# The 2 MB weight loads of a two-layer decoder step, laid out in DRAM as four blocks of 512 KB

## What was changed

Each load is cut into blocks of `BLOCK` = 1024 columns. In DRAM a load is now its blocks one after another, and in a block the 128 partitions follow one another with rows of 4 KB and 512 unused bytes. A 2 MB load has four such blocks; the loads of 512 and 256 KB have one, and lie as before. The destination in the ring slot, the number of loads, their order, their waits and their semaphores are the same. The unused bytes of a 2 MB load grow from 64 KB to 256 KB. The host lays out `stream` to match.

```diff
+BLOCK = 2 * HALF
+
+def block_cols(lo, hi):
+    return min(hi - lo, BLOCK)
+
+DRAM_AT = [sum(P * (hi - lo) // block_cols(lo, hi) * (block_cols(lo, hi) + GAP) for lo, hi in zip(CUTS[:n], CUTS[1:]))
+           for n in range(len(CUTS))]
...
-                at = place(lo)
-                first = P * (lo + GAP * CUTS.index(lo))
-                rows_of = a["stream"][first:first + P * (hi - lo + GAP)].rearrange("(p n) -> p n", p=P)
-                return sp.dma_start(w[:, at:at + hi - lo], rows_of[:, 0:hi - lo])
+                at, n = place(lo), block_cols(lo, hi)
+                first = DRAM_AT[CUTS.index(lo)]
+                blocks = a["stream"][first:first + P * (hi - lo) // n * (n + GAP)].rearrange("(b p n) -> p b n", p=P, n=n + GAP)
+                return sp.dma_start(w[:, at:at + hi - lo].rearrange("p (b n) -> p b n", n=n), blocks[:, :, 0:n])
...
-    "stream": (P * (CUTS[-1] + GAP * (len(CUTS) - 1)),),
+    "stream": (DRAM_AT[-1],),
...
-        "stream": np.concatenate([np.pad(columns[:, lo:hi], ((0, 0), (0, GAP))).reshape(-1) for lo, hi in zip(CUTS, CUTS[1:])]),
+        "stream": np.concatenate([np.pad(columns[:, lo:hi].reshape(P, -1, block_cols(lo, hi)).transpose(1, 0, 2),
+                                         ((0, 0), (0, 0), (0, GAP))).reshape(-1) for lo, hi in zip(CUTS, CUTS[1:])]),
```

## What the kernel has to compute

```python
for l in range(DEPTH):                       # 2 layers
    x = x + 0.5 * swiglu(rmsnorm(x, norm_g[l, 0]), ffn_w_in[l, 0], ffn_w_out[l, 0])
    h = rmsnorm(x, norm_g[l, 1])
    m = conv_heads_mixer(h, ...) if l % 2 == 0 else pool_mixer(h, ...)
    x = x + m
    x = x + 0.5 * swiglu(rmsnorm(x, norm_g[l, 2]), ffn_w_in[l, 1], ffn_w_out[l, 1])
y = rmsnorm(x, final_norm_g)
```

## Baseline

| | us |
|---|---|
| median of 3 runs | 471.18 |
| lowest and highest | 471.09, 471.32 |
| the profiled execution, its own time | 469.23 |
| its span on the slowest core (core 6) | 467.2 |
| spans of the eight cores | 464.8 to 467.2 |

### Its profile

One profiled execution on the slowest core, in us unless ns is written; L12 is line 12 of the kernel. 1 busy time (PEld: TensorE's weight loads), 2 busy tenths in 40 slices (PEclk: granted clock), 3 DMA queues, 4 the chain that ended last, 5 costly groups with the idle time before them and its releaser, 6 DMA issues.

```text
span 467.2 us, 5887 instructions; the slowest of 8 cores (464.8 to 467.2 us)
## 1 busy us (share of the span) xinstructions
PE 366.8 (79%) x2340; PEld 188.8 (40%) x2340; DVE 62.2 (13%) x199; ACT 68.4 (15%) x187; POOL 15.0 (3%) x26
## 2 busy tenths in 40 slices
PE   2978989999996699999767768565867695756885
PEld 2722326899992353333222222222322431213552
DVE  1300101111158921000000100000001300000001
ACT  2100101200085342011110010000200110000201
POOL 1000000000024400000000000000000000000000
PEclk9999999999998859999989999999898899999899
DMA  7999999999999999999999999999999999999994
GB/s 218 319 340 342 342 342 341 351 341 341 344 344 347 339 347 339 338 327 356 344 346 341 346 345 345 345 342 349 342 346 346 327 328 348 339 349 338 338 327 173
DMA packets 13394, 156.13 MB, mean 334 GB/s; under 512 B 1532, under 2 KB 2172, under 8 KB 4408
## 3 DMA queue, kind: packets, MB, share of 16 engines
q1 hardware_dynamic: 12860, 154.95, 97.0%
q10 hardware_dynamic: 508, 0.80, 0.7%
HBM read 154.85 MB, written 0.91 MB: 333 GB/s over the span
## 4 chain that ended last, share of the span: by engine, by line
DMA 49%; PE 29%; SPq 9%; issue 4%; DVE 3%; ACT 2%; another core or an unknown queue 2%; DVEq 0%; ACTq 0%
DMA w_sb<-stream 49%; PE psum L736 15%; SPq L383 9%; PE psum L708 8%; ACT hidden_room_sb L545 2%; PE psum L681 1%; DVE taps_sum_sb L1058 1%; PE psum L656 1%; PE psum L814 1%; DVE taps_sum_sb L1053 0%; PE psum L907 0%; PE psum L917 0%; PE psum L805 0%; PE psum L800 0%
## 5 line engine op out<-in xcount | busy, mean ns | idle before, releaser
L736 PE MATMUL psum<-w_sb,norm_room_sb 128*64 128x512 f32 (+2 forms) x640 | 141.9, 588 | 45.7 <-DMA w_sb<-stream 40.1
L736 PEld LDWEIGHTS psum<-w_sb,norm_room_sb 128*64 128x64 f32 x640 | 49.4, 145 | 128.8 <-issue 125.0
L681 PE MATMUL psum<-w_sb,norm_room_sb 128*32 128x512 f32 (+1 forms) x576 | 53.6, 522 | 7.5 <-DMA w_sb<-stream 7.4
L736 PE MATMUL psum<-w_sb,hidden_room_sb 128*64 128x512 f32 x176 | 45.0, 655 | 14.4 <-DMA w_sb<-stream 14.4
L708 PE MATMUL psum<-hidden_room_sb,w_sb 128*128 128x96 f32 x352 | 39.7, 275 | 0.0
L708 PEld LDWEIGHTS psum<-hidden_room_sb,w_sb 128*128 128x128 f32 x352 | 39.5, 192 | 0.4 <-issue 0.4
L681 PEld LDWEIGHTS psum<-w_sb,norm_room_sb 128*32 128x32 f32 x576 | 20.7, 110 | 39.1 <-issue 36.4
L736 PEld LDWEIGHTS psum<-w_sb,hidden_room_sb 128*64 128x64 f32 x176 | 14.7, 150 | 42.7 <-issue 42.7
L1120 DVE SCALAR_TENSOR_TENSOR w_sb<-psum,r_sb,norm_room_sb 128x512 f32<-128x512 f32 (+1 forms) x9 | 6.4, 707 | 160.2 <-PE psum L736 125.0
L889 PE MATMUL psum<-w_sb,hidden_room_sb 128*64 128x256 f32 x168 | 20.3, 383 | 4.3 <-DMA w_sb<-stream 4.2
L656 PE MATMUL psum<-x_room_sb,w_sb 128*128 128x96 f32 x96 | 13.3, 301 | 9.4 <-DVE x_room_sb L945 8.9
(11 more groups left out here) (104 smaller groups left out, 144.3 us busy)
## 6 DMA issues: line engine op xcount, KB each, us to landing
w_sb<-stream SPq DMA_DIRECT2D x70, 2048.0 KB, 48.8
w_sb<-stream SPq DMA_DIRECT2D x13, 512.0 KB, 30.9
w_sb<-stream SPq DMA_DIRECT2D x2, 256.0 KB, 16.5
x_gains_sb<-x_gains ACTq DMA_DIRECT2D x1, 404.0 KB, 7.3
new_c<-h_c_sb SPq DMA_DIRECT2D x1, 256.0 KB
new_a<-ext_a_sb SPq DMA_DIRECT2D x1, 220.0 KB
par_sb<-par ACTq DMA_DIRECT2D x1, 192.0 KB, 13.6
y<-w_sb SPq DMA_DIRECT2D x1, 160.0 KB
```

The lines of the kernel that those rows point to most:

```text
L681: mm = pe.matmul(psum[s * GROUP:(s + 1) * GROUP, EARLY_BANK[t] + g, 0:2 * width], xn[:, k, g * GROUP:(g + 1) * GROUP], weights(c, at + 2 * ...
L736: mm = pe.matmul(psum[half_rows(h), b, 0:rhs[h].shape[-1]], lhs[h], rhs[h], start=start, stop=stop)
```

## Expected

The prediction took the stream of weights to bound the kernel. It added 11 us for the smaller pieces and nothing for the issue side to 471.2 us, giving 482 us, with a range of 467 to 498.

## Timing with the edit

Slower: a run takes 3.4% more time than it did.

| | before, us | changed, us |
|---|---|---|
| median of 4 runs each | 471.13 | 487.73 |
| lowest and highest | 470.76, 471.32 | 486.63, 487.93 |
| the profiled execution, its own time | 469.23 | 487.93 |
| its span on the slowest core | 467.2 | 486.0 |

The changed kernel is slower: its time is 1.0345 of the time before, with a 95% interval of 1.0326 to 1.0364, or 16.6 us more. The two profiled executions lie somewhat further apart, by 18.7 us.

A forecast was written before the change was run, and what follows sets the result against it.

The forecast's parts named there:

- the stream of weights bounds the kernel: Whole span: load queue busy 97%, about 345 GB/s per core; a slower stream moves the end almost by its own difference.
- the nearest measurement: Closing 512 KB pieces, 443 to 451 us: cores 1 and 3 move 327 and 326 GB/s at DMA share 1.00.
- at most 27 us: Seventy 2 MB loads: at 327 instead of 348 GB/s, 147 MB take 449 instead of 422 us.
- the discount on these 27 us: Seventy 2 MB loads: somewhat under half, 11 us, counted, since closing pieces have four completions per 2 MB, changed loads one.
- a queue full of pieces would cost nothing: Issue side, sync engine: with four times the pieces the queue fills sooner, but the engines stay fed; nothing added.
- the queue to be full after about two loads: Sync engine's queue: with four times the pieces per load, full after about two loads, an estimated 12 us of work.
- the queue is full by rows: Near the end, a 128-row issue holds the sync engine about 5 us, once 8.10 us; read as a row limit.
- The way to the other side: DRAM reads: four blocks side by side spread better, stream gains 1.5%, about 6 us, giving 465 us; faster by over 0.2%: 0.20.

## Looking back

### Why the prediction had the direction right and the size too small

The main cause of the 16.6 us: cutting each 2 MB load into 512 pieces of 4 KB instead of 128 of 16 KB adds 6 to 8 ns for each further piece (8.1 ns by the 4 KB pieces, 5.9 ns by pieces of 8 KB) in DMA engines that have no idle time. The rate of a core fell from 343 to 332 GB/s, and 146.8 MB at those rates take 428.0 and 442.2 us, 14.2 us more. Most of what is left is the end of the stream, where the 16 engines finish further apart: about 4 us. (Both figures are from the two profiled executions, which lie 18.7 us apart.) With the same 4 KB pieces laid next to one another instead of in blocks the kernel took 487.1 us, so the blocks are not the cause (the kernel before took 469.9 us beside that run); with pieces of 8 KB it took 475.6 us, about a third of the way from 469.9 us, as the third of the added pieces asks; with pieces of 16 KB spread over the same larger stretch of DRAM it took 469.7 us. Where in the path of a piece the 6 to 8 ns arise, and whether they belong to the piece or to the break in DRAM behind it, no run shows.

Point by point:

- The prediction said that the stream of weights bounds the kernel and that its end moves by about what the stream gains or loses. That held: the last load landed 18.2 us later (mean of the eight cores), of which 14.2 us are the rate and about 4 us the end of the stream, and the two profiled executions lie 18.7 us apart.
- It took the 512 KB loads that close the stream, with their rows of 4 KB, as the nearest measurement, and read 327 against 348 GB/s, at most 27 us. The place to look was right, the size was not: the 348 came from windows of 20 us. Over 400 us the rate before is 343, and that of the changed kernel is 332. The closing loads of the kernel before took 197 to 200 ns per 4 KB piece (cores 1 and 6, 445 to 455 us), and the pieces of the changed loads 196 ns. Four of the former against one piece of 16 KB (760.9 ns) are 28 to 41 ns more, or 16 to 23 us over the 70 loads, so the trace of before held a closer upper bound than the rates of short windows.
- The step that failed is the discount on these 27 us. The prediction took "somewhat under half, 11 us" of the 27, because the closing loads have four completions per 2 MB where the changed loads keep one, and an unknown part of their slowness might be that. The trace of before could have settled it: the 4-byte packet that reports an engine's share of a load takes 9 ns, so three more per 2 MB are 27 ns, beside an added 3 x 8 pieces per engine at 8.1 ns, which are 195 ns. Nearly all of the closing loads' slowness belonged to the pieces. The term said 11 us and measured 14.2 us. That it came so near is partly luck: the 27 us were too large and the discount was too large, and the two errors pulled against each other. With the 12% that those 27 of 222 ns support, the same 27 us would have given 24 us.
- The prediction had no term for the end. The 16 DMA engines drift apart further with 4 KB pieces: the last was 7.4 us behind the mean of the sixteen, 2.7 us before. Over the last microseconds of the stream that costs 3.4 to 4.2 us by the DMA share of two cores. The drift is larger with more pieces (3.4 us with 8 KB pieces; 3.0 us with 16 KB pieces and at most five loads in flight), but their number is not all of it: with 4 KB pieces laid side by side it was 9.8 us. What makes one engine fall behind the others was not tried, and no run took the drift away by itself.
- It said that a queue full of pieces would cost nothing, and that was so: limited to five loads in flight, the kernel with 16 KB pieces took 469.8 us against 469.9 us. It expected the queue to be full after about two loads. From issue to landing fewer than five were in flight (30.1 us at 6.3 us each); counted in pieces still to be fetched when an issue of the sync engine ended, it was 3.5 loads near the start and 2.2 to 2.8 loads near 435 us (cores 1 and 6), so the estimate was low early and nearly right late. Its reading that the queue is full by rows is borne out in kind only: an issue that was held for over 3 us ended with 1075 to 1167 rows still to be fetched before the change, and those of the 2 MB loads with 1122 to 1795 pieces after it, so no one number is the limit.
- The way to the other side, a gain of 1.5% from blocks that spread the reads better, did not show. With 4 KB pieces the DMA engines took 785.3 ns per 16 KB in blocks and 788.3 ns without them, 0.4% apart, and the two kernels' times (487.7 and 487.1 us, from two series of runs) don't differ by more than their runs do.

The chain of waits is misleading here. Of the chain that ended last it gave the issues of the sync engine 9% before and 61% after, as if they had become the limit. They only show that the queue is full: the issuing engine stands behind DMA engines whose share is 1.00. Limiting the loads in flight to five in the old layout made the sync engine wait 386 us for landings, and cost nothing.

The Trainium skill, in "DMA: Bandwidth & Descriptors", section "Why small descriptors are slow (HBM only)", names a fixed overhead of about 3 cycles per packet, beside 32 bytes per cycle. By that, with one packet for each piece, an estimate for 16 KB is 512 + 3 cycles in one piece and 512 + 12 in four, 1.7% more. This case's traces agree in kind and not in size: the mean per 16 KB rose from 760.9 to 785.3 ns, 3.2%. The measurement decides.

### What to carry to other kernels

When the DMA share is 1.00 over most of the span, the number of contiguous pieces is itself a cost: here even 4 KB pieces gave away 3.2% of the rate against 16 KB pieces, and 8 KB pieces about 1%. Keep the rows of a load contiguous as far as the slot in on-chip memory allows. If a kernel already has some loads with the new shape, compare the durations of single packets there, completions included, rather than the GB/s of short windows, and look at the last microseconds of the stream for engines that finish early.

### What the runs showed that was not expected

- The price of a piece showed in full, although a 16 KB piece took 760.9 ns on average and 611 ns in its 5th percentile, so a fifth of its time was already something else than its fastest transfer. The mean rose by as much as the fastest case did: 24.4 ns and 25 ns per 16 KB.
- The 16 engines of one queue drift apart along the stream, and more with more pieces: from 400 to 440 us the last was 2.7 us behind the mean with 16 KB pieces and 7.4 us with 4 KB pieces in blocks. With 16 KB pieces it made little difference whether five or eight loads were in flight (3.0 and 2.7 us).
- Spreading the rows of 16 KB further apart, with 2048 instead of 512 unused bytes, changed nothing (ratio 0.9992, 0.9983 to 1.0002).
- The mean granted clock of TensorE is lower in the changed kernel, 0.900 to 0.937 against 0.931 to 0.952 before. It does not make the time: in one run of the kernel before, four cores had 0.797 to 0.803, and the kernel took 469.71 us, no more than its median of 469.89 us.
